# Softmax probabilities scaled on ScalarE in four copies, and some small parts put ahead of the weight splits

## The edit

The multiplication of a group's four blocks of probabilities by the inverse sums, one GpSimd instruction of 128 x 1024, becomes four ScalarE copies of 128 x 256 with a scale per row, three steps after the group's scores. The keys are turned one step earlier. The high and low parts of keys and probabilities stand ahead of the weights' split of their step. The four sigmoids come one to three steps later.

```diff
--- before.py
+++ after.py
@@ -110,7 +110,7 @@
 B_MULT_AT = {AT["v", 4 * c + 3] + 3: c for c in range(2)}
 GATE_AT = {AT["gate", PPC * c + PPC - 1] + 1: c for c in range(4)}
 
-TURN_KEYS_AT = CONVP + 6
+TURN_KEYS_AT = CONVP + 5
 S0, STEP = CONVP + 9, 8
 SCORE_AT = {S0 + STEP * g: g for g in range(GROUPS)}
 TURN_AT = {S0 + STEP * g + 7: g for g in range(GROUPS)}
@@ -149,7 +149,7 @@
 
 PLACES = landing_places()
 G_LAST = max(p for p, (place, _) in PLACES.items() if place[0] == "g")
-SIGMOID_AT = {YC - 1: 0, YC: 1, YC + 1: 2, YC + 2: 3}
+SIGMOID_AT = {YC + 1: 0, YC + 2: 1, YC + 3: 2, YC + 5: 3}
 
 
 def block_program(nc, x_rows, first, pieces0, pieces, table, vectors, biases, out):
@@ -349,15 +349,7 @@
 
         @block.gpsimd
         def _(pool):
-            def normalize(g):
-                pool.wait_ge(inverted, g + 1)
-                nc.gpsimd.tensor_tensor(prob[:, :, :], prob[:, :, :],
-                                        rden[:, g % 2, :].unsqueeze(2).broadcast_to([P, 4, 256]), ALU.mult)\
-                  .then_inc(normalized, 1)
-
             nc.gpsimd.memset(k_lo[:, :, :].bitcast(F32), 0.0).then_inc(k_cleared, 1)
-            for g in range(GROUPS):
-                normalize(g)
 
         @block.tensor
         def _(pe):
@@ -858,6 +850,13 @@
                     act.wait_ge(b_turned, c)
                 nc.scalar.activation(b_cols, bank[:, B_BANKS[c], :], ACT.Copy).then_inc(b_read, 1)
 
+            def normalize(g):
+                act.wait_ge(inverted, g + 1)
+                for i in range(4):
+                    last = nc.scalar.activation(prob[:, i, :], prob[:, i, :], ACT.Copy,
+                                                scale=rden[:, g % 2, i:i + 1])
+                last.then_inc(normalized, 1)
+
             def conv_hi():
                 act.wait_ge(y_ready, 1)
                 nc.scalar.activation(g_lo[:, N:2 * N], y32[:, 0:N], ACT.Copy).then_inc(y_hi, 1)
@@ -891,8 +890,8 @@
                     o_hi_part(WEIGH_AT[p])
                 if p - 2 in SCORE_AT:
                     exps(SCORE_AT[p - 2])
-                if p in TURN_AT:
-                    probs_hi_part(TURN_AT[p])
+                if p - 3 in SCORE_AT:
+                    normalize(SCORE_AT[p - 3])
 
             def sigmoid(c):
                 act.wait_ge(gate_read, c + 1)
@@ -909,12 +908,15 @@
                     kv_read()
                 if p in B_READ_AT:
                     b_rows(B_READ_AT[p])
+
+                if p == TURN_KEYS_AT:
+                    k_hi_part()
+                if p in TURN_AT:
+                    probs_hi_part(TURN_AT[p])
                 split_hi(p + AHEAD)
                 if p == CONVP:
                     square_root(2, 20)
                     q_hi_part(1)
-                if p == TURN_KEYS_AT:
-                    k_hi_part()
                 if p - 1 in CONV_AT:
                     tap0(CONV_AT[p - 1])
                 if p - 2 in B_MULT_AT and B_MULT_AT[p - 2] == 0:
@@ -1249,8 +1251,6 @@
                     maximum(SCORE_AT[p - 1])
                 if p - 3 in SCORE_AT:
                     inverse(SCORE_AT[p - 3])
-                if p - 1 in TURN_AT:
-                    probs_lo_part(TURN_AT[p - 1])
                 if p - 1 in WEIGH_AT:
                     o_lo_part(WEIGH_AT[p - 1])
 
@@ -1289,13 +1289,15 @@
                     kv_sums()
                 if p in GATE_AT:
                     gate(GATE_AT[p])
+                if p == TURN_KEYS_AT + 1:
+                    k_lo_part()
+                if p - 1 in TURN_AT:
+                    probs_lo_part(TURN_AT[p - 1])
                 weights(p)
                 if p == CONVP:
                     v_lo_part()
                     norm_keys()
                     q_lo_part(1)
-                if p == TURN_KEYS_AT + 1:
-                    k_lo_part()
                 if p - 1 in CONV_AT:
                     conv_u(CONV_AT[p - 1])
                 if p - 2 in CONV_AT:
```

## What the kernel has to compute

```python
h = rms_norm(x, mix_norm)
p = h @ w_in                                   # B | C | v_c | q | k | v
y_conv = (gb * causal_depthwise_conv(gc * vc, conv_w)) @ w_conv_out
q = rms_norm(q, q_norm)                        # 16 heads of 64
k = rms_norm(k, k_norm)                        # 2 heads
scores = einsum('bnqhgd,bnkhd->bnhgqk', qb, kb) * scale      # window 128
scores = where(mask, scores, NEG_INF)
probs = softmax(concatenate([scores, sink], -1), -1)[..., :-1]
y_attn = einsum('bnhgqk,bnkhd->bnqhgd', probs, vb) @ w_attn_out
g = sigmoid(h @ w_branch_gate + b_branch_gate)
x = x + (g[0] * y_conv + g[1] * y_attn) @ w_out
```

## Baseline

| | before |
|---|---|
| time, median of 3 runs | 423.78 us (423.55 to 424.79) |
| the profiled execution's own time | 424.35 us |
| its span on the slowest core | 422.6 us |
| spans of the 8 cores | 421.9 to 422.6 us |
| TensorE busy | 415.0 us (98%) |
| VectorE busy | 310.8 us (74%) |
| ScalarE busy | 269.8 us (64%) |
| GpSimd busy | 8.3 us (2%) |
| granted TensorE clock | 0.998 to 1.000 |

### One profiled run, no edit

One profiled execution on the slowest core, in us unless ns is written; L12 is line 12 of the kernel. 1 busy time (PEld: TensorE's weight loads), 2 busy tenths in 40 slices (PEclk: granted clock), 3 DMA queues, 4 the chain that ended last, 5 costly groups with the idle time before them and its releaser, 6 DMA issues.

```text
span 422.6 us, 5702 instructions; the slowest of 8 cores (421.9 to 422.6 us)
## 1 busy us (share of the span) xinstructions
PE 415.0 (98%) x2029; PEld 343.8 (81%) x2029; DVE 310.8 (74%) x439; ACT 269.8 (64%) x387; POOL 8.3 (2%) x9
## 2 busy tenths in 40 slices
PE   8999999999999999999999999999999999999996
PEld 5778888888888888888898988987587888888885
DVE  2859655555555545544888899899899999999991
ACT  3757544544544444536977765678578998888770
POOL 0000000000000000000000101101000000000000
PEclk9999999999999999999999999999999999999999
DMA  8999999966668676475999999999999999999910
GB/s 205 317 325 332 336 311 333 308 206 186 178 178 224 192 199 197 146 216 156 304 293 319 323 292 313 251 343 327 343 318 331 333 330 298 329 335 328 311 45 25
DMA packets 30988, 112.34 MB, mean 266 GB/s; under 512 B 3568, under 2 KB 3568, under 8 KB 30960
## 3 DMA queue, kind: packets, MB, share of 16 engines
q1 hardware_dynamic: 30528, 110.90, 83.9%
q10 hardware_dynamic: 432, 1.08, 1.2%
HBM read 111.44 MB, written 0.52 MB: 265 GB/s over the span
## 4 chain that ended last, share of the span: by engine, by line
PE 87%; DMA 5%; DVE 4%; ACT 2%; issue 1%; SPq 1%; ACTq 0%; DVEq 0%
PE bank L373 25%; PE bank L377 25%; PE bank L374 25%; PE bank L396 7%; DMA x<-x_rows 5%; PE bank L410 4%; DVE w_lo L985 2%; PE bank L542 1%; ACT w_hi L682 1%; SPq L343 1%; PE bank L518 1%; PE bank L519 0%; ACT k_hi L846 0%; SPq L322 0%; DVE prob L1212 0%
## 5 line engine op out<-in xcount | busy, mean ns | idle before, releaser
L985 DVE TENSOR_TENSOR w_lo<-raw,w_hi 128x1024 fp32r<-128x1024 f32 x156 | 190.2, 1239 | 38.3 <-ACT w_hi L682 36.6
L682 ACT ACTIVATE w_hi<-raw 128x1024 fp32r<-128x1024 f32 x152 | 159.7, 1061 | 85.8 <-PE bank L377 82.2
L373 PE MATMUL bank<-w_hi,h 128*128 128x512 f32 (+1 forms) x344 | 135.5, 396 | 1.5 <-DVE h L993 1.0
L374 PE MATMUL bank<-w_hi,h 128*128 128x512 f32 (+1 forms) x344 | 132.2, 386 | 0.0
L377 PE MATMUL bank<-w_lo,h 128*128 128x512 f32 (+1 forms) x344 | 96.9, 386 | 0.0
L373 PEld LDWEIGHTS bank<-w_hi,h 128*128 128x128 f32 x344 | 64.9, 189 | 15.2 <-DVE h L993 2.1
L377 PEld LDWEIGHTS bank<-w_lo,h 128*128 128x128 f32 x344 | 63.3, 188 | 14.4 <-DVE w_lo L985 1.5
L374 PEld LDWEIGHTS bank<-w_hi,h 128*128 128x128 f32 x344 | 65.0, 189 | 11.7
L374 PE MATMUL bank<-w_hi,g_lo 128*128 128x512 f32 x172 | 67.0, 389 | 0.0
L373 PE MATMUL bank<-w_hi,g_hi 128*128 128x512 f32 x164 | 64.8, 395 | 0.0
L377 PE MATMUL bank<-w_lo,g_hi 128*128 128x512 f32 x164 | 47.0, 389 | 0.0
(11 more groups left out here) (127 smaller groups left out, 271.2 us busy)
## 6 DMA issues: line engine op xcount, KB each, us to landing
raw<-w_slabs SPq DMA_DIRECT2D x168, 512.0 KB, 10.7
g_land<-w_slabs SPq DMA_DIRECT2D x24, 512.0 KB, 13.2
h_land<-w_slabs SPq DMA_DIRECT2D x10, 512.0 KB, 10.9
raw<-w_pieces SPq DMA_DIRECT2D x3, 768.0 KB, 10.8
x<-x_rows SPq DMA_DIRECT2D x2, 512.0 KB, 19.1
x<-biases ACTq DMA_DIRECT2D x2, 512.0 KB, 9.2
raw<-first SPq DMA_DIRECT2D x2, 384.0 KB, 4.9
out<-x SPq DMA_DIRECT2D x2, 256.0 KB, 2.1
```

The costliest lines, as they stand in the source:

```text
L373: pe.matmul(dst, hi, w_hi[:, slot, cols], start=first, stop=False)
L374: pe.matmul(dst, lo, w_hi[:, slot, cols], start=False, stop=False)
L682: nc.scalar.activation(w_hi[:, ring(p), :], raw_piece(p), ACT.Copy).then_inc(hi_made, 1)
L985: nc.vector.tensor_tensor(lo, raw_piece(p), hi, ALU.subtract).then_inc(lo_made, 1)
```

## Timing with the edit

About level: a run takes 0.17% less time than it did.

| | before | after |
|---|---|---|
| time, median of the runs behind the ratio | 424.14 us | 423.46 us |
| ratio to before, 95% interval | | 0.9983 (0.9975 to 0.9991) |
| span of the slowest core, profiled execution | 422.6 us | 422.0 us |
| TensorE idle, 215 to 235 us, all cores | 0.58 to 0.59 us | 0.14 to 0.15 us |
| TensorE idle, 235 to 280 us, all cores | 0.00 us | 0.00 us |

The account below looks back on a forecast made before the run. TensorE was taken to bound the kernel, with gains only where it waits in the mixer. 423.8 - 0.5 - 0.7 = 422.6 us, 8 times in 10 between 421.9 and 423.9 us.

Parts of the forecast that it names:

- TensorE's two waits in the mixer: Gaps before the first scores (0.59 us) and the last weighing (0.81 us); claimed as the most to be won, 1.40 us.
- First term: Before the first scores: ScalarE's k_hi copies, one step earlier and ahead of the split, end sooner, k_lo too; 0.5 us.
- Second term: Before the last weighing: VectorE without GpSimd gets at least 0.6 us back, earlier groups' relief adding up; counted 0.7 us.
- the order of splits and parts: In the last group: claimed hardly to matter, as the pieces behind are used whole; no size given.
- The cost of the copies: On ScalarE: 16 scaled copies cost 7.6 us, by the k_hi copies' 1.90 us for four; later sigmoids empty the fullest stretch.
- The normalised rows: After ScalarE's scaling: claimed to come about when GpSimd brought them.
- The forecast way of ending slower: ScalarE delivers weights' high parts late, VectorE then TensorE wait 0.5 us or more in four groups; about 425.5 us.
- The sum: Whole kernel: 423.8 us less 0.5 and 0.7 us gives 422.6 us.

## Afterwards

### Why the prediction was right, and which of its terms were off

The kernel became 0.17% faster (0.9983, 0.9975 to 0.9991), because TensorE waits less in the mixer: 0.59 us less in all from 215 to 300 us. By place, 0.44 us of it is the wait before the first scores (0.59 to 0.15 us on every core) and 0.15 us the wait before the last weighing (0.82 to 0.67 us). By cause, the earlier keys and the scaling on ScalarE carry it together, in about equal shares. With the keys moved alone TensorE idled 0.28 us less, with the scaling alone 0.37 us less, and with both, but the probabilities' parts left behind the splits, 0.69 to 0.81 us less. Putting those parts ahead of the splits takes about 0.2 us back.

- That only TensorE's two waits in the mixer, 1.40 us together, could be won: right. TensorE did not idle between 235 and 280 us before or after, and no kernel that was run gained more than 1.24 us by its idle time.
- First term, 0.5 us from the keys: right in mechanism and size at that place, 0.44 us. The step named two moves, one step earlier and ahead of the split. The first gave it all: the four copies of the keys' high part now run ahead of the copy of B's rows, which is worth 0.49 us, while the same two splits still stand ahead of them. What the step left out is that an earlier TensorE can wait longer later. With the keys moved alone the last wait grew from 0.81 to 0.96 us, and 0.28 us were left of the gain.
- Second term, 0.7 us from VectorE freed of GpSimd's multiplication: this is the step that was mis-sized. The last wait fell by 0.13 us by its row, and 0.37 us is what the scaling alone gave. That a subtraction stretches beside GpSimd was right, and 2.7 us of VectorE's work did go. The step said that the relief of earlier groups adds up. It does not: ahead of the last group VectorE reads the third panel of the gates, and it came there just as TensorE finished it (0.04 us after) already in the kernel before. With the scaling alone it came earlier and stood 0.84 us for TensorE, so its lead at the last group's mask was 8.00 us as before. Only the relief of the last group counted, 0.62 us, and 0.30 us of it went into a wait for a high part that stands behind ScalarE's four copies. That run's last wait fell from 0.81 to 0.45 us. With the earlier keys and later sigmoids added it was 0.48 us: a relieved VectorE follows the earlier TensorE, so the keys cost next to nothing there. The order of the probabilities' parts then took it to the 0.68 us of the changed kernel.
- That the order of splits and parts hardly matters for the last group: true, as in both orders VectorE's low part there starts 0.66 us behind the start of the gate's reading. But the order mattered in the group before it, which the step did not price. There ScalarE stood 2.04 us for TensorE's turning with a runnable split behind it, VectorE stood 0.83 us for the high part, and with the parts put back behind the splits the last wait was 0.48 us in place of 0.68 us.
- What else the second term could not have reached: 0.66 us of VectorE's queue ahead of the last low part were the reading of the last gate. With that reading two steps later the wait was gone (0.67 to 0.02 us of idle time).
- The cost of the copies, 7.6 us on ScalarE: it was 1.69 us a group, 6.8 us in four, as each copy from SBUF took 0.42 us of the queue against 0.475 us for the copies of the keys. Between 280 and 290 us ScalarE was busy 9.10 us against 9.19 us before, and 9.14 us with the scaling alone and the sigmoids where they stood: the copies pushed other work behind that window, and the later sigmoids did not empty it. The normalised rows came in time for TensorE. The price was paid elsewhere, in VectorE's waits for the weights' high parts, which grew from 1.5 to 3.8 us. The forecast way of ending slower, 0.5 us or more of TensorE's time in each of four groups, did not happen, as TensorE idled 0.00 us between 235 and 280 us. Its 425.5 us was also not the sum of its terms: four times 0.5 us on 423.8 us is 425.8 us, and 425.3 us with the keys' gain.
- The sum: the forecast gain of 1.2 us lies outside the interval of the measured one, 0.38 to 1.06 us; it was 0.5 us too large, which the second term explains. The time, 423.46 us, lies inside the range and 0.86 us above the forecast. The rest of that distance is the starting point, 423.8 us from three runs, which 14 runs put at 424.14 us.

Three of the sigmoids come two steps later and the last one three (not one to three steps). That move was not run alone. The last wait was 0.45 to 0.46 us with the scaling alone and 0.45 to 0.48 us with the keys and the later sigmoids added, so no effect of it is seen there.

The figures of TensorE's idle time are read from one profiled execution of eight cores each. The timed ratios agree with them, but their intervals, 0.16 to 0.27% wide, would not by themselves tell the parts of the change apart.

### What to carry to other kernels

When work leaves one engine to relieve a second, ask what the second will wait for next: here VectorE lost 2.7 us of work and took on 2.3 us of new waits for the engine that had been given the copies. In a kernel whose engines walk one numbered stream, look for the last place where the relieved engine must wait for the bottleneck: here a reading of TensorE's result, reached 0.04 us after it was there. Relief ahead of that place is lost in it, so price only the work behind it. And where an engine would stand for a part's input, the split that can run should go first: the other order cost about 0.2 us here.

### What the runs showed of the hardware

- GpSimd's multiplication of 128 x 1024 with both inputs in SBUF made VectorE's subtraction with both inputs in SBUF stand, not slow down: it ended 1.07 to 1.09 us after GpSimd did in 32 of 32 cases, wherever it had started, so that 1.22 us became 1.58 to 2.48 us.
- A VectorE subtraction with one input in PSUM was untouched: the 64x512 low part that started at 285.03 us in the kernel before, wholly inside GpSimd's 284.50 to 286.39 us, took 0.69 us, and 0.69 us in the kernel after too, where GpSimd did nothing. The Trainium skill, page "SBUF — State Buffer", section "Who interferes with whom", states that a VectorE instruction with at most one SBUF input, outside the two-port modes, does not contend with GpSimd; by that rule, the trace agrees.
- GpSimd took 1.893 us for what ScalarE does in four copies in 1.69 us.
